# Filter spectra in a stage of their own, and both orders of a long convolution in one stage

**Trace summary.** The page is one execution under the profiler, slowest core; times in us unless marked ns, Lnnn a source line. Parts: engine busy times, 40 slices in busy tenths (PEclk is TensorE's granted clock), DMA queues, the critical chain, the costliest instruction groups (busy, mean ns, idle before and its releaser), DMA issues. The chain is left out here.

```text
span 3677.8 us, 35640 instructions
## 1 busy us (share of the span) xinstructions
PE 3107.0 (84%) x13906; PEld 1850.2 (50%) x13906; DVE 1126.8 (31%) x2287; ACT 747.2 (20%) x1627; POOL 272.3 (7%) x374
## 2 busy tenths in 40 slices
PE   7999975877777588999898999899867683978998
PEld 3458634444344455676455664555533242464574
DVE  3440711000000201154210472433038686210252
ACT  2111810000000102343200581100011120121341
POOL 0000001000000000000000120011014142000000
PEclk9999986988898799999999999999978787999999
DMA  6663416999999311200012100122130113111200
GB/s 223 240 235 111 158 46 217 362 366 360 365 359 367 107 40 35 76 6 23 1 35 70 70 2 0 60 83 95 66 126 6 35 32 120 66 37 49 80 1 23
DMA packets 247041, 437.02 MB, mean 119 GB/s; under 512 B 27641, under 2 KB 108057, under 8 KB 246908
## 3 DMA queue, kind: packets, MB, share of 16 engines
q1 hardware_dynamic: 233420, 400.49, 31.2%
q0 software_dynamic: 8368, 26.31, 2.2%
q10 hardware_dynamic: 5120, 8.39, 0.6%
HBM read 401.85 MB, written 32.52 MB: 118 GB/s over the span
## 5 line engine op out<-in xcount | busy, mean ns | idle before, releaser
L2056 PE MATMUL moe_ph<-moe_w,moe_x_T 128*64 128x256 f32 x2048 | 274.4, 428 | 141.0 <-DMA moe_w<-w 121.9
L300 PE MATMUL hyena_in_main<-hT,second_weights 128*128 128x256 f32 (+1 forms) x1024 | 330.5, 486 | 1.4 <-PEq L940 1.4
L2056 PEld LDWEIGHTS moe_ph<-moe_w,moe_x_T 128*64 128x64 f32 x2048 | 161.9, 155 | 256.7 <-issue 179.2
L300 PEld LDWEIGHTS hyena_in_main<-hT,second_weights 128*128 128x128 f32 x1024 | 194.5, 190 | 137.2 <-issue 124.0
L300 PE MATMUL swa_in_main<-hT,second_weights 128*128 128x512 f32 (+1 forms) x576 | 190.9, 492 | 6.6 <-DMA second_weights<-b_w_in 5.2
L1352 PE MATMUL qkv_main<-hT,first_weights 128*128 128x512 f32 (+1 forms) x384 | 167.8, 580 | 0.9 <-PEq L940 0.9
L300 PEld LDWEIGHTS swa_in_main<-hT,second_weights 128*128 128x128 f32 x576 | 110.4, 192 | 87.4 <-issue 74.8
L2169 DVE TENSOR_TENSOR moe_act_rows<-moe_ph,moe_act 128x256 f32<-128x256 f32 x32 | 13.6, 425 | 435.2 <-PE moe_ph L2056 435.2
L807 DVE TENSOR_REDUCE mla_att_stat<-mla_att_scores 128x1 f32<-128x768 f32 (+1 forms) x80 | 68.1, 851 | 165.7 <-PE mla_att_scores L749 154.3
L2078 PE MATMUL moe_py<-moe_w,moe_act_T 128*64 128x512 f32 x512 | 116.9, 598 | 2.1 <-ACT moe_act_T L2150 2.1
L1413 DVE RECIPROCAL qkv_root<-qkv_root 128x512 f32<-128x512 f32 (+1 forms) x24 | 77.3, 3220 | 133.6 <-ACT qkv_root L1386 133.6
(11 more groups left out here) (423 smaller groups left out, 4944.2 us busy)
## 6 DMA issues: line engine op xcount, KB each, us to landing
moe_w<-w SPq DMA_DIRECT2D x96, 2048.0 KB, 16.4
first_w_out<-w_mod SPq DMA_DIRECT2D x12, 2048.0 KB
mixT<-w_mod SPq DMA_DIRECT2D x12, 2048.0 KB, 8.0
first_weights<-w_in SPq DMA_DIRECT2D x16, 1024.0 KB
second_weights<-c_w_in SPq DMA_DIRECT2D x16, 1024.0 KB
second_weights<-b_w_in SPq DMA_DIRECT2D x10, 1024.0 KB
scr_expert_rows<-moe_y ACTq DMA_DIRECT2D x64, 128.0 KB, 6.4
second_weights<-a_w_in SPq DMA_DIRECT2D x7, 1024.0 KB
```

The lines of the kernel that those rows point to most:

```text
L300: mm = pe.matmul(main[u][0:unit.rows, 0:unit.cols], lhsT, rhs, start=(c == 0), stop=(c == r.kc - 1))
L2056: mm = pe.matmul(bank[half * T:(half + 1) * T, 0:HF], x_T[s][:, c, :], w[s][:, c, half * HF:(half + 1) * HF], start=(c == 0), stop=(c == K ...
```

**Starting point.**

| | us |
|---|---|
| time, median of 3 runs (3677.67 to 3682.36) | 3682.32 |
| the profiled execution's own time | 3679.66 |
| its span in the profile | 3677.8 |
| TensorE (PE) busy | 3107.0 (84%) |
| VectorE (DVE) busy | 1126.8 (31%) |
| ScalarE (ACT) busy | 747.2 (20%) |
| GpSimd (POOL) busy | 272.3 (7%) |

**Reference program.**

```python
def hyena_filters(n, f_w1, f_b1, f_freq, f_w2, f_b2, f_w3):
    ...
    h = jnp.sin(freq * (z @ f_w1 + f_b1))
    h = jnp.sin(freq * (h @ f_w2 + f_b2))
    h = (h @ f_w3).astype(jnp.float32).reshape(n, 2, C_ORDER, C_WIDTH)
    deltas = jnp.abs(jnp.linspace(C_MIN_DECAY, C_MAX_DECAY, C_WIDTH, dtype=jnp.float32))
    return h * jnp.exp(-t[:, :, None, None] * deltas)

def bidir_long_conv(u, h_fwd, h_bwd, bias):
    n = u.shape[1]
    lag0 = h_fwd[:1] + h_bwd[:1]
    k = jnp.concatenate([lag0, h_fwd[1:], jnp.zeros((1, C_WIDTH), jnp.float32), h_bwd[:0:-1]], axis=0)
    uf = jnp.fft.rfft(u.astype(jnp.float32), n=2 * n, axis=1)
    kf = jnp.fft.rfft(k, axis=0)
    y = jnp.fft.irfft(uf * kf[None], n=2 * n, axis=1)[:, :n]
    return (y + u.astype(jnp.float32) * bias.astype(jnp.float32)).astype(u.dtype)

def hyena_mixer(hx, hc, ...):
    def run(h):
        n = h.shape[1]
        p = h @ w_in
        u = short_conv(p[..., :(C_ORDER + 1) * C_WIDTH], conv_w, conv_b)
        gate = p[..., (C_ORDER + 1) * C_WIDTH:]
        v, *gx = jnp.split(u, C_ORDER + 1, axis=-1)
        filt = hyena_filters(n, f_w1, f_b1, f_freq, f_w2, f_b2, f_w3)
        z = v
        for o in range(C_ORDER):
            z = gx[o] * bidir_long_conv(z, filt[:, 0, o], filt[:, 1, o], filt_bias[o])
        return (z * jax.nn.silu(gate)) @ w_out
```

**Modification.** The filter's hidden layer is computed twice, on partitions 0 to 63 and 64 to 127. A new stage, `filter_spectra`, computes the filter rows of both orders, their transforms, and sums and differences of the even and odd results (the spectrum at a frequency and at its mirror), and stores twelve spectra of 1 MB in DRAM. The convolution stage now runs both orders: it loads a spectrum for each transform of the signal, forms the signal's sums and differences and multiplies on VectorE in operations of 1024 and 2048 elements; GpSimd no longer multiplies spectra, but applies the last gate to the result, which stays in `hT`, where the output projection reads it. The tile of the output weights exists earlier and serves as room for spectra; the weights are loaded at the last step of the convolution stage. The stage that loaded rope tables, output weights and weights ahead is gone; the rope tables stay in place, and the output projection loads the weights of the next layer.

```diff
@@ -2275,7 +2275,7 @@
         c[f"icos{n}"] = np.ascontiguousarray((np.cos(ph) * 2 / n).T.astype(f))
         c[f"isin{n}"] = np.ascontiguousarray((np.sin(ph) * 2 / n).T.astype(f))
     c["filter_z"] = np.ascontiguousarray(np.concatenate(z).T)
-    c["decay"] = np.concatenate(decay)
+    c["half_decay"] = np.concatenate(decay) / f(2)
     return c
@@ -2457,10 +2457,10 @@
     n_z = 2 * C_BANDS + 1
     with Stage(nc, "hidden") as st:
-        z, w1, w2 = st.sb("z", [n_z, TOK]), st.sb("w1", [n_z, C_FFN]), st.sb("w2", [C_FFN, C_FFN])
-        cols = st.sb("cols", [C_FFN, 3])
-        h1, arg, turns = st.sb("h1", [C_FFN, TOK]), st.sb("arg", [C_FFN, TOK]), st.sb("turns", [C_FFN, TOK])
-        y = st.psum("y", [C_FFN, 2 * BANK])
+        z, w1, w2 = st.sb("z", [n_z, TOK]), st.sb("w1", [n_z, 2 * C_FFN]), st.sb("w2", [C_FFN, 2 * C_FFN])
+        cols = st.sb("cols", [P, 3])
+        h1, arg, turns = st.sb("h1", [P, TOK]), st.sb("arg", [P, TOK]), st.sb("turns", [P, TOK])
+        y = st.psum("y", [P, 2 * BANK])
         s_in = st.sem("loaded")
         s_mm = st.sem("product_done")
         s_step = st.sem("vector_step")
@@ -2471,9 +2471,11 @@
             @block.sync
             def _(sp):
                 sp.dma_start(z[:], a["filter_z"]).then_inc(s_in, 16)
-                sp.dma_start(w1[:], a["f_w1"]).then_inc(s_in, 16)
-                sp.dma_start(w2[:], a["f_w2"]).then_inc(s_in, 16)
-                sp.dma_start(cols[:], a["f_cols"]).then_inc(s_in, 16)
+                for half in range(2):
+                    at = slice(half * C_FFN, (half + 1) * C_FFN)
+                    sp.dma_start(w1[:, at], a["f_w1"]).then_inc(s_in, 16)
+                    sp.dma_start(w2[:, at], a["f_w2"]).then_inc(s_in, 16)
+                    sp.dma_start(cols[at, :], a["f_cols"]).then_inc(s_in, 16)
                 for (name, seg), tile in tables.items():
                     sp.dma_start(tile[:], rows(a[f"{name}{2 * SEGS[seg][2] * P}"])).then_inc(s_tables, 16)
@@ -2481,18 +2483,18 @@
             @block.tensor
             def _(pe):
-                pe.wait_ge(s_in, 64)
+                pe.wait_ge(s_in, 112)
                 for layer, (w, rhs) in enumerate(((w1, z), (w2, h1))):
                     if layer:
                         pe.wait_ge(s_sin, 1)
                     for lo, hi in ((0, BANK), (BANK, TOK)):
-                        mm = pe.matmul(y[:, lo:hi], w[:], rhs[:, lo:hi], start=True, stop=True)
+                        mm = pe.matmul(y[:, lo:hi], w[:], rhs[0:w.shape[0], lo:hi], start=True, stop=True)
                     mm.then_inc(s_mm, 1)
             @block.vector
             def _(dve):
-                dve.wait_ge(s_in, 64)
+                dve.wait_ge(s_in, 112)
                 for layer in range(2):
                     dve.wait_ge(s_mm, layer + 1)
                     nc.vector.tensor_scalar(arg[:], y[:, 0:TOK], cols[:, layer:layer + 1], cols[:, 2:3],
@@ -2526,6 +2528,170 @@
                 st.clear_last_pool(pool)
+SPECTRA = [(order, half, seg, k) for order in range(2) for half in range(2) for seg in ("x", "ctx")
+           for k in range(SEGS[seg][2])]
+KINDS = 4
+class Banks:
+    def __init__(self, n, readers):
+        self.n, self.reader = n, readers
+    def upto(self, q):
+        return sum(1 for r in self.reader[:q + 1] if r == self.reader[q])
+def filter_spectra(nc, a, h2, tables, spectra, decay, consts):
+    jobs = [(order, half, seg) for order in range(2) for half in range(2) for seg in ("x", "ctx")]
+    steps = [("rows", 0)]
+    for j in range(len(jobs)):
+        if j + 1 < len(jobs):
+            steps.append(("rows", j + 1))
+        steps += [("turn", j, k) for k in range(SEGS[jobs[j][2]][2])]
+    first, readers = {}, []
+    for step in steps:
+        first[step] = len(readers)
+        nb = SEGS[jobs[step[1]][2]][2]
+        readers += ["vector"] * (4 * nb) if step[0] == "rows" else ["scalar"] * KINDS
+    banks = Banks(8, readers)
+    turns = [step for step in steps if step[0] == "turn"]
+    nth = {step: t for t, step in enumerate(turns)}
+    def last_of_rows(j):
+        return first["rows", j] + 4 * SEGS[jobs[j][2]][2] - 1
+    def last_turn(j):
+        return ("turn", j, SEGS[jobs[j][2]][2] - 1)
+    with Stage(nc, "spectra") as st:
+        cos, sin = ({seg: tables[name, seg] for seg in SEGS} for name in ("cos", "sin"))
+        w, other = st.sb("w", [P, 2, D]), st.sb("w_other", [P, 2, D])
+        lag0 = st.sb("lag0_bias", [1, 2 * D])
+        h_cos, h_sin = ([st.sb(f"filter_{n}{b}", [P, XT, HALF]) for b in range(2)] for n in ("cos", "sin"))
+        parts = [st.sb(f"parts{b}", [P, KINDS, HALF]) for b in range(2)]
+        room = consts["w_out"][:].rearrange("p c n -> p (c n)").rearrange("p (b k n) -> p b k n", b=4, k=KINDS)
+        K = [room[:, b] for b in range(3)]
+        bank = [st.psum(f"bank{b}", [P, BANK]) for b in range(8)]
...
+        n_in = 6
+        with nc.Block() as block:
+            @block.sync
+            def _(sp):
+                def of(direction):
+                    return a["f_w3"][:, 2 * direction * D:2 * (direction + 1) * D].rearrange("p (o n) -> p o n", o=2)
+                for tile, first_direction in ((w, 0), (other, 1)):
+                    sp.dma_start(tile[0:C_FFN], of(first_direction)).then_inc(s_in, 16)
+                    sp.dma_start(tile[C_FFN:P], of(1 - first_direction)).then_inc(s_in, 16)
+                sp.dma_start(lag0[:], a["filt_bias"]).then_inc(s_in, 16)
+                sp.dma_start(decay[:], rows(a["half_decay"])).then_inc(s_in, 16)
+                for t in range(len(turns)):
+                    sp.wait_ge(s_K, 2 * t + 2)
+                    sp.dma_start(spectra[t], K[t % 3]).then_inc(s_stored[t % 3], 16)
+                for b in range(3):
+                    sp.wait_ge(s_stored[b], 16 * len(range(b, len(turns), 3)))
+            @block.tensor
+            def _(pe):
+                def free(q):
+                    if q >= 8:
+                        pe.wait_ge(s_rows if readers[q - 8] == "vector" else s_parts, banks.upto(q - 8))
+                    return bank[q % 8]
+                pe.wait_ge(s_w, 2)
+                for step in steps:
+                    j = step[1]
+                    order, half, seg = jobs[j]
+                    _, at, nb = SEGS[seg]
+                    ch = slice(half * HALF, (half + 1) * HALF)
+                    q = first[step]
+                    if step[0] == "rows":
+                        for c in range(2 * nb):
+                            cols = slice((at + c) * P, (at + c + 1) * P)
+                            pair = [free(q), free(q + 1)]
+                            for e in range(2):
+                                part = slice(e * C_FFN, (e + 1) * C_FFN)
+                                pe.matmul(pair[e][:], h2[part, cols], w[part, order, ch], start=True, stop=True)\
+                                    .then_inc(s_mm, 1)
+                            q += 2
+                    else:
+                        k = step[2]
+                        pe.wait_ge(s_rows, banks.upto(last_of_rows(j)))
+                        pe.wait_ge(s_lag, j + 1)
+                        for table, src in ((cos, h_cos[j % 2]), (sin, h_sin[j % 2])):
+                            for parity in range(2):
+                                b = free(q)
+                                for c in range(nb):
+                                    row = parity * nb + c
+                                    mm = pe.matmul(b[:], table[seg][:, row, k * P:(k + 1) * P], src[:, row, :],
+                                                   start=(c == 0), stop=(c == nb - 1))
+                                mm.then_inc(s_mm, 1)
+                                q += 1
+            @block.scalar
+            def _(act):
+                for t, step in enumerate(turns):
+                    if t >= 2:
+                        act.wait_ge(s_K, 2 * t - 2)
+                    for kind in range(KINDS):
+                        q = first[step] + kind
+                        act.wait_ge(s_mm, q + 1)
+                        nc.scalar.activation(parts[t % 2][:, kind, :], bank[q % 8][:], ACT.Copy).then_inc(s_parts, 1)
+            @block.vector
+            def _(dve):
+                dve.wait_ge(s_in, 16 * n_in)
+                for part, op in ((slice(0, C_FFN), ALU.add), (slice(C_FFN, P), ALU.subtract)):
+                    nc.vector.tensor_tensor(w[part], w[part], other[part], op).then_inc(s_w, 1)
+                for step in steps:
+                    j = step[1]
+                    order, half, seg = jobs[j]
+                    _, at, nb = SEGS[seg]
+                    ch = slice(half * HALF, (half + 1) * HALF)
+                    q = first[step]
+                    if step[0] == "rows":
+                        if j >= 2:
+                            dve.wait_ge(s_mm, first[last_turn(j - 2)] + KINDS)
+                        for c in range(2 * nb):
+                            for h in (h_cos, h_sin):
```

(207 more changed lines are left out.)

207 lines of the change are left out of this document (13 added, 194 removed).

**Predicted.** The prediction took TensorE to bound the filter stage and VectorE the convolution stage: 427 us become 153 + 224 + 14 = 391, 36 us less, so 3646 us, range 3612 to 3684.

**Effect.** The edit saved 1.7% of the run time.

The changed kernel takes 3619.2 us (3617.22 to 3623.62), against 3682.34 for the kernel before on the same chip: a ratio of 0.9831, 95% interval 0.9814 to 0.9848, or 63 us less. The prediction was 3646 us, in a range of 3612 to 3684.

The account below looks back on a forecast made before the run.

Parts of the forecast that it names:

- VectorE was slowed by GpSimd: Old convolution stages: VectorE's 512-wide multiplications cost 1007 ns beside GpSimd's 1709 ns, and 0.68 us undisturbed.
- The filter stage: 153 us were predicted: New filter stage: 110 us of TensorE work, plus 20 for weights and decay, 14 slow start, 9 tail.
- 128 x 0.86 = 110 us of PE: Filter stage: 512-wide products on TensorE at full clock, each two records of 0.45 us, hold 110 us.
- The 14 us for TensorE's slow start: Filter stage: 14 us added to TensorE's 110 us for its slow start.
- The two other terms: Filter stage: 20 us for 5 MB of weights and decay that VectorE awaits entirely, and 9 us for the tail.
- The convolution stage: 224 us were predicted: New convolution stage, VectorE the bound: 154 us of its work plus first turn, transform waits, GpSimd's disturbance and tail.
- where 154 were predicted: Convolution stage, VectorE's work: twelve turns of about 11.5 us, 138 us, and 16 us of gating.
- 38 were predicted (14 and three times 8): Convolution stage: TensorE's first turn costs 14 us; VectorE waits about 8 us after each long inverse, three times.
- 12 us were charged for next to nothing: Convolution stage: GpSimd's gating disturbs VectorE for 12 us.
- its 20 us for the tail: Convolution stage's end: last gate rows queue behind the 4 MB output weights, some 20 us with the tail.
- The stretch ahead of the output projection: 14 us predicted: Before the output projection: 30.2 us shrink to about 14; nothing is stored and reloaded, weights arrive earlier.
- The way to slower: Convolution stage: TensorE stays at 1.2 GHz through gaps, stage up to about 300 us, time about 3720; slower 0.09.

**Why the prediction was right, and where it was short.**

**What made the kernel faster.** The largest part is that VectorE no longer shares the spectral products with GpSimd. A chain of measured kernels leads from before to after in four steps:

| step | time, us | gain, us |
|---|---|---|
| the kernel before | 3682.2 | |
| GpSimd leaves the spectral product, VectorE does all of it | 3652.0 | 30.2 |
| the two filter products of a pair run side by side on two halves of the array | 3643.6 | 8.4 |
| spectra stored in DRAM, mirrored frequencies, both orders in one stage, the result kept in SBUF | 3629.7 | 13.9 |
| the output weights are loaded inside the convolution, the load stage goes | 3619.2 | 10.5 |

In the stages, the first step took the convolution from 397.9 to 368.9 us and the second to 356.4; the third left 348.1 for filter stage and convolution together. The last step made the convolution 8.7 us longer again and the stretch between it and the output projection's first product 19.9 us shorter (28.1 to 8.2).

In its trace the kernel of the second step came to the changed stages 2.6 and 2.9 us later than those before and behind it in the table, though nothing differs ahead of them; without that, the second and the third step would gain some 11 us each.

The shares depend on this order. With the pairs alone undone in the changed kernel the time rose by 30.8 us, to 3650.0, where they gain 8.4 in the old stages. Without pairs, filter stage and convolution took 388.4 us with the weights' load, or some 380 without its 8.7 us (an estimate from these runs), against the 368.9 of the old stages. So the rearrangement pays only together with the pairs. Which of its parts gains what no run shows.

The forecast time was 27 us too long, and 25 of that are the filter stage; the 5 us by which the stretch behind the convolution was overestimated make up for the 5 by which the convolution was underestimated.

**VectorE was slowed by GpSimd: right.** The prediction took the 1007 ns of a 512-wide product for GpSimd's doing and 0.68 us for the undisturbed cost. Without GpSimd the same products took 685 ns. One operation of each engine side by side took about 1.7 us, and with one 1024-wide product given back to GpSimd in the changed kernel, VectorE's neighbouring operation took 3.37 us instead of 1.22: they alternate rather than share. The Trainium skill has this rule on its page "SBUF — State Buffer" (section "SBUF: two separate sides"): the pair of ports that the two share is an exclusive lock, and a VectorE instruction with two inputs in SBUF contends with a GpSimd instruction that reads SBUF. The traces agree: every one of these operations has two inputs in SBUF, and the 2.2 us by which GpSimd's product outlasted VectorE's are the 2.2 by which VectorE's next one was longer.

**The filter stage: 153 us were predicted, 127.9 measured.** This is the step that failed: "128 x 0.86 = 110 us of PE". It counted 48 filter products of 64 rows at the cost of full ones. The change doubles the hidden layer on partitions 64 to 127 and issues the products in pairs, and a pair takes about as long as one: eight products took 3.84 us as pairs and 7.1 us without. With the pairs undone the stage took 157.6 us, close to the prediction. The diff showed it: two operand slices on disjoint partition halves, issued next to each other. The page "TensorEngine Tiling (Array Packing)" of the Trainium skill (section "Key Properties") says that different tiles can execute matrix products in parallel, with tiles tied to partitions; the run with the pairs undone bears it out. The 14 us for TensorE's slow start were too much as well, and for the same reason: the first twelve products, partly at the 1.2 GHz level, took 8.5 us as pairs, 2.7 more than at full clock (1.5 times the 3.84 us are 5.8), but 20.8 one by one, 10.5 more than twelve times 0.86 us. The two other terms held: VectorE waited 21.3 us for the weights and the decay, where 20 were allowed, and from TensorE's last product to the stage's end it was some 7 us, where 9 were.

**The convolution stage: 224 us were predicted, 229.1 measured.** VectorE is busy for 156 us of it, where 154 were predicted, and a turn takes 11.8 where 11.5 were. What it waits for, in the waits of the kernel after (who waited for whom: us in total, times, longest):

```profile
DVE hT L2954 <- DMA conv_g<-scr_u: 29.3, 10, 11.6
...
DVE conv_signal L2915 <- ACT last_w_out L2900: 25.2, 4, 8.1
...
DVE conv_product L2922 <- DMA last_w_out<-scr_spectra: 9.1, 2, 7.7
```

And the end of the stage on VectorE:

```profile
3050.04 0.49 DVE L2954 TENSOR_TENSOR hT<-conv_bank,conv_g 128x128 f32<-128x128 f32 x2 [1.94 <-DMA conv_g<-scr_u]
3062.10 0.49 DVE L2954 TENSOR_TENSOR hT<-conv_bank,conv_g 128x128 f32<-128x128 f32 x2 [11.57 <-DMA conv_g<-scr_u]
```

The waits for the next transform are 25.2 us, the first turn's 8.1 among them, where 38 were predicted (14 and three times 8). GpSimd's gates hardly disturb VectorE, which mostly waits at that time; one of its operations beside a gate took 1.75 us instead of 1.22. So 12 us were charged for next to nothing. Against that, the prediction had no term for the gate tiles and spectra that come late because their loads are issued only after GpSimd has freed a buffer, in the order of one queue: 29.3 us and 9.1 us. 11.6 of the 29.3 are the wait behind the 4 MB of output weights, which the prediction did have in its 20 us for the tail. So it is luck that the sum came out: some 24 us too much for TensorE and GpSimd against some 27 too little for late loads.

**The stretch ahead of the output projection: 14 us predicted, 8.2 measured.** Right in kind: the output weights arrive earlier. With the load stage put back, the stretch was 28.1 us and the kernel 10.5 us slower, although the convolution was then 8.7 us shorter. That the result is no longer stored and reloaded counts for little here: with the load stage, the stretch took 29.4 to 30.5 us with the store and 28.1 without.

**The way to slower did not happen.** It would have been TensorE staying at 1.2 GHz through the convolution stage, with 138 us of work becoming up to 276. Its granted clock there was 0.81 and its busy time 152 us. After a gap of 14.1 us, for one, its products ran at 0.51 for 6.2 us and at 1.00 for the 23.2 us that followed.

**What to carry to other kernels.**

Before giving a share of an elementwise product to GpSimd, compare VectorE's time per operation with and without it in the trace: one operation of each engine took about 1.7 us here, in which VectorE alone does more than two (0.60 us each), and the help cost 30 us. When two products use only 64 rows each, put them on different halves of the partitions and issue them next to each other, above all where TensorE is the bound. And price each part of a large rearrangement by itself, with the same work inside the bounds that are compared: here half of the gain came from taking GpSimd out of the product, which needs no rearrangement, and the rearrangement itself paid only together with the pairs.

**What was not expected of the hardware.**

Products of 64 rows issued one by one kept TensorE busy for 20.77 of 20.80 us at a granted clock of 0.50 throughout; the same products in pairs took 8.5 us at a mean of 0.71. So a busy engine in the profile is no sign by itself that the clock will rise, and pairs were worth 12.3 us at this place, where at full clock twelve products would save about 4.9 (1.5 times the 3.3 us that they save on eight). Later stretches of single 64-row products, between full ones, ran at full clock (a granted clock of 1.00, with 1.02 us for two records that start 0.43 us apart).
